# Sparse attention: the softmax divisor moves from the probabilities to the attention's output

## The diff under test

The exponentials in `p_a` stay unscaled: the multiplies on POOL and DVE and their two semaphores go, and the transposes wait for the exponentials alone. DVE takes the reciprocals of a unit's four sums in one instruction, into a new small tile `rc_pair`. After the values' matmuls, PE transposes eight reciprocal columns, each read as a broadcast of 64 or 128 columns, into the second bank of the same PSUM set, where they stand as rows repeated over the partitions of their head. ACT copies the product to `mixed` as before, and DVE then multiplies that part of `mixed` by the second bank, which drains the set.

```diff
-            def normalise_probabilities():
-                for v, (qb, g) in enumerate(a_units()):
-                    n = (qb + 1) * P
-                    for i in range(N_POOL):
-                        after(pool, rca_ready, 4 * v + i + 1)
-                        nc.gpsimd.tensor_scalar(p_a[:, g, i, 0:n], p_a[:, g, i, 0:n], rca[:, v % 2, i:i + 1], None, ALU.mult).then_inc(pa_pool, 1)
...
# ACT
-                        A(mixed[...], bank(ev)[:, 0:HALF]..., ACT.Copy).then_inc(drained_of(ev), 1)
+                        A(mixed[...], bank(ev)[:, 0:HALF]..., ACT.Copy).then_inc(va_copied, 1)
...
# DVE
-                def normalise(v, i):
-                    after(dve, exa_done, 4 * v + i + 1)
-                    if v >= 2 and i < N_POOL:
-                        after(dve, pa_pool, N_POOL * (v - 2) + i + 1)
-                    V.reciprocal(rca[:, v % 2, i:i + 1], sma[:, v % 2, i:i + 1]).then_inc(rca_ready, 1)
-                def scale_probabilities(v, i):
-                    after(dve, rca_ready, 4 * v + i + 1)
-                    V.tensor_scalar(p_a[:, g, i, 0:n], p_a[:, g, i, 0:n], rca[:, v % 2, i:i + 1], None, ALU.mult).then_inc(pa_dve, 1)
+                def invert_sums(v):
+                    qb, g = units[v]
+                    after(dve, exa_done, 4 * v + 4)
+                    if qb < NB - 2:
+                        wait_full(dve, ("VA", qb + 2))
+                    V.reciprocal(rc_pair[:, qb % 2, :, g], sma[:, v % 2, :]).then_inc(rca_ready, 1)
+                def scale_values(qb):
+                    job = ("VA", qb)
+                    after(dve, va_copied, NB - qb)
+                    part = mixed[:, 0:4, qb * P:(qb + 1) * P]
+                    V.tensor_tensor(part, part, bank(job)[:, HALF:T].rearrange("p (t q) -> p t q", q=P), ALU.mult).then_inc(drained_of(job), 1)
...
# DVE, after the score of head i of unit v
-                        if prev:
-                            normalise(*prev)
-                            if prev[1] >= N_POOL:
-                                scale_probabilities(*prev)
-                        prev = (v, i)
+                        if v and i == 1:
+                            invert_sums(v - 1)
+                        if i == 3 and held:
+                            scale_values(held.pop())
...
+                    elif ev[0] == "VA" and ev[1]:
+                        held.append(ev[1])
+                    elif ev[0] == "VA":
+                        scale_values(ev[1])
...
# PE
-                        after(pe, pa_pool, N_POOL * units.index((qb, g)) + N_POOL)
-                        after(pe, pa_dve, (4 - N_POOL) * (units.index((qb, g)) + 1))
+                        after(pe, exa_done, 4 * units.index((qb, g)) + 4)
...
+                        after(pe, rca_ready, 2 * (NB - qb))
+                        for i in range(4):
+                            for g in (1, 0):
+                                m = DH * g + DH
+                                ins = nc.tensor.transpose(dst[0:m, HALF + i * P:HALF + (i + 1) * P], rc_pair[:, qb % 2, i, g:g + 1].to_broadcast([P, m]), ident)
```

More of the change, by code:

```diff
@@ L246 @@
 SETS = 4
-N_POOL = 3
 FIRST_SEL = (B_HEADS - 1) * NB + 4
@@ L412, in program @@
         mxa, nba, sma, rca = (cst(n, [P, 2, 4]) for n in ("mxa", "nba", "sma", "rca"))
+        rc_pair = at("rc_pair", [P, 2, 4, 2], f32, TAB + 1920)
         qs, nqs = cst("qs", [P, NB]), cst("nqs", [P, NB])
@@ L439, in program @@
          dve_step, src_done, idx_done, exb_done, xm_done, kvhi_done, kvlo_done, qmhi_done, pthi_done, rcolm_ready, sum_pool, xm_out, ab_ready, rca_ready,
-         rstd_ready, exa_done, pa_pool, pa_dve, root_done, lam_step, ms_done, memn_done, out_read, nbm_ready, pm_ready,
+         rstd_ready, exa_done, va_copied, root_done, lam_step, ms_done, memn_done, out_read, nbm_ready, pm_ready,
          gate_c, conv_done, silu_done, ahi_done, alo_done, rsm_done, sum_done, phi_done, plo_done, product_done, first_kept, second_read, c12_read, c21_read, gate_done, ga_done, xraw_done, xsum_done, up_read, qhi_done, qlo_done, vb_read, v_out, idx_dma, idx_rest, qa_dma, probe_done, count_done, low_done, thr_done, halves_go,
@@ L444, in program @@
              "mem_dma", "dve_step", "src_done", "idx_done",
-             "exb_done", "xm_done", "kvhi_done", "kvlo_done", "qmhi_done", "pthi_done", "rcolm_ready", "sum_pool", "xm_out", "ab_ready", "rca_ready", "rstd_ready", "exa_done", "pa_pool", "pa_dve", "root_done", "lam_step", "ms_done",
+             "exb_done", "xm_done", "kvhi_done", "kvlo_done", "qmhi_done", "pthi_done", "rcolm_ready", "sum_pool", "xm_out", "ab_ready", "rca_ready", "rstd_ready", "exa_done", "va_copied", "root_done", "lam_step", "ms_done",
              "memn_done", "out_read", "nbm_ready", "pm_ready", "gate_c", "conv_done", "silu_done",
@@ L473, in program @@
             idx_done: len(SEL) * I_HEADS, exb_done: 2 * B_HEADS * NB, ab_ready: B_HEADS * NB, exa_done: 8 * NB,
-            pa_pool: 2 * N_POOL * NB, pa_dve: 2 * (4 - N_POOL) * NB, rca_ready: 8 * NB, root_done: 1, out_read: KC - 1, nbm_ready: 8, pm_ready: 8,
+            rca_ready: 2 * NB, va_copied: NB, root_done: 1, out_read: KC - 1, nbm_ready: 8, pm_ready: 8,
             gate_c: NF, conv_done: 2 * NF, silu_done: NF, scaled: NF - 1, ahi_done: FG[0], alo_done: FG[0], rsm_done: B_HEADS,
@@ L1072, in _ @@
                         nc.gpsimd.tensor_copy(mask_row[:, T - P:T], cmask).then_inc(mask_ready, 1)
-                        normalise_probabilities()
                     if OM <= n < OM + KC:
@@ L1346, in _ @@
                         qb = ev[1]
-                        A(mixed[:, 0:4, qb * P:(qb + 1) * P], bank(ev)[:, 0:HALF].rearrange("p (t q) -> p t q", q=P), ACT.Copy).then_inc(drained_of(ev), 1)
+                        A(mixed[:, 0:4, qb * P:(qb + 1) * P], bank(ev)[:, 0:HALF].rearrange("p (t q) -> p t q", q=P), ACT.Copy).then_inc(va_copied, 1)
                         if qb == 1:
@@ L1949, in _ @@
                 units = a_units()
-                def normalise(v, i):
+                def invert_sums(v):
                     qb, g = units[v]
-                    n = (qb + 1) * P
-                    after(dve, exa_done, 4 * v + i + 1)
-                    if v >= 2 and i < N_POOL:
-                        after(dve, pa_pool, N_POOL * (v - 2) + i + 1)
-                    V.reciprocal(rca[:, v % 2, i:i + 1], sma[:, v % 2, i:i + 1]).then_inc(rca_ready, 1)
-                def scale_probabilities(v, i):
-                    qb, g = units[v]
-                    n = (qb + 1) * P
-                    after(dve, rca_ready, 4 * v + i + 1)
-                    V.tensor_scalar(p_a[:, g, i, 0:n], p_a[:, g, i, 0:n], rca[:, v % 2, i:i + 1], None, ALU.mult).then_inc(pa_dve, 1)
+                    after(dve, exa_done, 4 * v + 4)
[7 more added lines that the diff above has]
+                    V.tensor_tensor(part, part, bank(job)[:, HALF:T].rearrange("p (t q) -> p t q", q=P), ALU.mult).then_inc(drained_of(job), 1)
                 def scale_head(h):
@@ L1969, in scale_head @@
                                     ALU.mult).then_inc(rsm_done, 1)
-                prev = None
+                held = []
                 for ev in a_events():
@@ L2000, in _ @@
                     elif ev[0] == "KV":
[L2001 to L2005, removed]
                         keep_memory(ev[1])
+                    elif ev[0] == "VA" and ev[1]:
+                        held.append(ev[1])
+                    elif ev[0] == "VA":
+                        scale_values(ev[1])
                     if ev == ("SA",) + units[-1] + (3,):
-                        normalise(*prev)
-                        scale_probabilities(*prev)
-                        prev = None
+                        invert_sums(len(units) - 1)
                 wait_full(dve, a_transposes(*units[-1])[-1])
@@ L2516, in _ @@
                                     wait_drained(pe, ("TA", qb, g, k))
-                                ins = M(dst[DH * g:DH * g + DH, 0:HALF], va[:, k, :], pt_a[:, 1 - g, k, :], start=(k == 0), stop=(k == qb))
+                                M(dst[DH * g:DH * g + DH, 0:HALF], va[:, k, :], pt_a[:, 1 - g, k, :], start=(k == 0), stop=(k == qb))
+                        after(pe, rca_ready, 2 * (NB - qb))
[3 more added lines that the diff above has]
+                                ins = nc.tensor.transpose(dst[0:m, HALF + i * P:HALF + (i + 1) * P], rc_pair[:, qb % 2, i, g:g + 1].to_broadcast([P, m]), ident)
                     ins.then_inc(full_of(ev), 1)
```

## The computation

```python
logits = jnp.einsum('bqhd,bqkd->bqhk', qa_b, k_sel, preferred_element_type=jnp.float32) * A_HEAD_DIM ** -0.5
logits = jnp.where(valid[:, :, None, :], logits, -jnp.inf)
p = jax.nn.softmax(logits, axis=-1)
return jnp.einsum('bqhk,bqkd->bqhd', p.astype(v_sel.dtype), v_sel)
...
mixed = jnp.concatenate([out_a.reshape(b, s, -1), out_b.reshape(b, s, -1)], axis=-1)
h = h + mixed @ w_out[l]
```

## Where the time went without the edit

| | |
|---|---|
| time, median of 3 runs | 3106.49 us (3104.66 to 3107.85) |
| profiled execution, its own time as the span from first to last instruction | 3103.8 us |
| PE, DVE, ACT, POOL busy over the span | 96%, 71%, 48%, 23% |
| PE busy in the stage of layer 0, 430 to 590 us | 146.0 of 160 us |
| DVE busy there | 112.8 us |
| ACT busy there | 99.4 us |
| POOL busy there | 89.3 us |
| granted TensorE clock, 450 to 470 us and 1960 to 1980 us | 0.83 |
| granted TensorE clock, rest of the stage in both layers | 1.00 |

### Profiler output for the unedited kernel

One profiled execution on the slowest core, in us unless ns is written; L12 is line 12 of the kernel. 1 busy time (PEld: TensorE's weight loads), 2 busy tenths in 40 slices (PEclk: granted clock), 3 DMA queues, 4 the chain that ended last, 5 costly groups with the idle time before them and its releaser, 6 DMA issues.

```text
span 3103.8 us, 40425 instructions
## 1 busy us (share of the span) xinstructions
PE 2971.4 (96%) x14952; PEld 2463.6 (79%) x14952; DVE 2197.9 (71%) x3593; ACT 1498.0 (48%) x2557; POOL 707.7 (23%) x390
## 2 busy tenths in 40 slices
PE   7998889999999999999999989899999999999998
PEld 5788886788887888888777978767888788888877
DVE  6677887442559989888548688763443899999783
ACT  6368866432444333344324788663332533334442
POOL 1122026322131222211221310552213222222021
PEclk9999999999999999999999999999999999999999
DMA  6553750433342222264344477104325222224542
GB/s 223 164 154 117 152 123 18 136 111 97 64 109 70 88 88 82 82 217 143 113 134 124 130 178 146 57 26 146 128 56 121 70 82 82 82 82 149 168 131 75
DMA packets 314050, 350.32 MB, mean 113 GB/s; under 512 B 21872, under 2 KB 244592, under 8 KB 313344
## 3 DMA queue, kind: packets, MB, share of 16 engines
q1 hardware_dynamic: 298912, 314.20, 34.6%
q0 software_dynamic: 6656, 16.78, 2.9%
q10 hardware_dynamic: 8288, 16.78, 1.6%
HBM read 270.04 MB, written 111.21 MB: 123 GB/s over the span
## 4 chain that ended last, share of the span: by engine, by line
PE 73%; DVE 11%; ACT 9%; issue 4%; DMA 3%; POOL 1%; SPq 0%; ACTq 0%; DVEq 0%; POOLq 0%
PE ps L2329 27%; PE ps L2593 8%; PE ps L2595 8%; PE ps L2594 8%; ACT above L1176 3%; PE ps L2364 3%; PE ps L2607 3%; PE ps L2608 3%; PE ps L2609 3%; PE ps L2517 2%; PE ps L2459 2%; PE ps L2510 1%; PE ps L2567 1%; PE ps L2396 1%; DMA h_t<-h_spill 1%
## 5 line engine op out<-in xcount | busy, mean ns | idle before, releaser
L1008 POOL TENSOR_TENSOR w_lo<-raw,w_hi 128x1024 fp32r<-128x1024 f32 (+4 forms) x124 | 267.3, 2163 | 847.8 <-ACT w_hi L1098 846.2
L2329 PE MATMUL ps<-xs_hi,w_hi 128*128 128x512 f32 (+2 forms) x1344 | 420.2, 394 | 14.2 <-POOL w_lo L1008 10.9
L2329 PE MATMUL ps<-xs_lo,w_hi 128*128 128x512 f32 (+2 forms) x1344 | 417.1, 392 | 0.0
L2329 PE MATMUL ps<-xs_hi,w_lo 128*128 128x512 f32 (+2 forms) x1344 | 416.9, 391 | 0.0
L2329 PEld LDWEIGHTS ps<-xs_hi,w_hi 128*128 128x128 f32 (+2 forms) x1344 | 250.8, 188 | 74.2 <-issue 15.2
L2329 PEld LDWEIGHTS ps<-xs_lo,w_hi 128*128 128x128 f32 (+2 forms) x1344 | 252.9, 188 | 55.7
L2329 PEld LDWEIGHTS ps<-xs_hi,w_lo 128*128 128x128 f32 (+2 forms) x1344 | 252.4, 188 | 55.4
L1052 POOL TENSOR_SCALAR p_a<-p_a,rca 128x1024 f32<-128x1024 f32 (+7 forms) x96 | 178.3, 1867 | 411.0 <-DVE rca L1956 410.8
L2593 PE MATMUL ps<-xs_hi,w_hi 128*128 128x512 f32 x672 | 262.8, 391 | 7.9 <-DVE w_lo L2173 4.4
L2595 PE MATMUL ps<-xs_hi,w_lo 128*128 128x512 f32 x672 | 262.2, 390 | 0.0
L2594 PE MATMUL ps<-xs_lo,w_hi 128*128 128x512 f32 x672 | 262.0, 390 | 0.0
(11 more groups left out here) (357 smaller groups left out, 6880.5 us busy)
## 6 DMA issues: line engine op xcount, KB each, us to landing
raw<-in_w_gu SPq DMA_DIRECT2D x48, 512.0 KB, 4.7
act_spill<-cv SPq DMA_DIRECT2D x44, 512.0 KB, 6.0
raw<-in_w_in SPq DMA_DIRECT2D x32, 512.0 KB, 5.3
qk_spill<-t_hi SPq DMA_DIRECT2D x24, 512.0 KB, 3.4
qk_spill<-t_lo SPq DMA_DIRECT2D x24, 512.0 KB, 3.7
k_b<-qk_spill SPq DMA_DIRECT2D x32, 384.0 KB
gate_e<-in_w_gu SPq DMA_DIRECT2D x20, 512.0 KB, 4.0
up_e<-in_w_gu SPq DMA_DIRECT2D x20, 512.0 KB, 5.3
```

The costliest lines, as they stand in the source:

```text
L1008: nc.gpsimd.tensor_tensor(w_lo[s][:, w], raw[s][:, w], w_hi[s][:, w].bitcast(f32), ALU.subtract).then_inc(lo_done, 1)
L2329: ins = M(dst[0:c, a:b], w[s][:, k * c:(k + 1) * c], xt[:, a:b], start=(at == 0 and w is w_hi and part == 0), stop=(at == kc - 1 and w is ...
```

## A guess before measuring

PE, DVE and ACT were taken to bound one another, with POOL off the chain. Per layer 8.2 + 1 + 2 - 8 = 3 us, 6 us in all, gave 3112 us, range 3098 to 3125.

## Timing with the edit

Run time went up by 0.60%.

The change makes the kernel slower: 3126.72 us (3124.07 to 3130.07, four runs), beside 3105.68 us for the kernel before (four runs). The ratio is 1.0060, with a 95% interval of 1.0048 to 1.0072, which is 15 to 22 us.

The account below looks back on a forecast made before the run.

Parts of the forecast that it names:

- its own sum: Per layer, transposes 8.2 plus hold 1 plus stage end 2 minus DVE's freed time 8: 3 us, 6 us in all.
- the hold: Values' PSUM set stays held until DVE has multiplied, put at 1 us a layer.
- DVE's freed time: Some 20 us of DVE's time come free; 8 us a layer lie on the chain, mostly around the first units.
- Transposes: PE gets eight transposes behind every product, on the chain each time: eight blocks of 1.02 us, 8.2 us a layer.
- The end of the stage: DVE stands in the last product's multiply before its subtractions, so the copy and reload behind come later: 2 us.
- the reload of h_t: At the stage's end, the reload comes later behind DVE's last multiply; part of the 2 us term.
- POOL's multiplies gave nothing of their own: POOL isn't on the chain; its 89.3 us of multiplies leave with next to no gain of their own.

Follow-up runs that it names:

- the relief alone: Changed kernel without the added transposes and values' multiply, set drained by ACT's copy, the 32 short reciprocals kept: 3096.48 us, 0.9971 of the kernel before.

## Looking back

### Why the prediction had the direction right and the size too small

The main cause of the slowdown is the transposes of the reciprocal columns: 64 a layer were put on PE's path. Without them alone the changed kernel took 1.0018 of the kernel before (3111.5 us), instead of 1.0060 of it (3126.7 us): 13 of some 19 us, 8 to 18 by the intervals. The prediction said slower, by 6 us, at 3112 us; the time came out just above its upper bound of 3125 us. The direction wasn't luck, since the transposes, its largest cost, were on PE's path at nearly the price it gave; but its own sum was a small rest of large terms, and it gave slower by over 0.2% a chance of only 0.45.

The stage of the first layer, from PE's first score to the output projection, grew from 156.36 to 165.65 us, 9.3 us, where the sum had 3. The step that failed most is the price of the hold, the second term below: 1 us assumed, 4.8 us measured. The credit for DVE's freed time, the fourth, was too large by 2.3 us. The four terms, by what the runs showed:

- Transposes, predicted at 8.2 us a layer by eight blocks of 1.02 us: 7.2 us. With them left out the stage took 158.50 us instead of 165.65. Each block stands 1.02 us on the chain, as predicted, and about an eighth of that would otherwise have been spent waiting.
- The set held until DVE has multiplied, predicted at 1 us: 4.8 us. With the set drained by ACT's copy the stage took 160.81 us instead of 165.65, and the kernel 3118.3 us. This is the term that was most mis-sized. The multiply stands in DVE's order behind the fourth head's score, so the set is free only 1.8 us after that score could begin; PE comes round to it after eight transposes, 1.0 us, and waits for the rest. The prediction named the hold but didn't follow the order of the four sets. In the changed kernel's trace PE waits 5.0 us a layer for that multiply. Whether an earlier place for the multiply in DVE's order would have been enough was not run.
- The end of the stage, predicted at 2 us: 2.9 us. The mechanism was right. DVE's three early subtractions came to stand behind the last multiply, and PE waited 2.6 us for the first of them. With them put ahead of the multiply the wait was gone, and the projection followed the last product after 2.60 us instead of 5.48. The whole stage of that kernel is only 1.1 us shorter (164.52 us), because its front took 1.8 us longer at a lower clock (last section), and its time, 3121.2 us, is not clear of noise; so the 2.9 us stand on the trace of this place alone. The chain went through the subtractions, not through the reload of h_t that the prediction also named.
- DVE's freed time, predicted to give back 8 us: 5.7 us. With nothing but the relief left, and the short reciprocals, the stage took 150.66 us instead of the 156.36 before, and the kernel 3096.5 us instead of 3106.9. DVE was busy for 14 us less a layer, but its wait for PE's scores went from 23.3 to 33.3 us. The place was right in part: 3.1 of the 5.7 us came back ahead of the first product, but at an equal granted clock only 1.3 to 1.4 of these 3.1 us remain (last section). This run doesn't tell DVE's relief from POOL's: both were gone in it, so that POOL's multiplies gave nothing of their own, as the prediction held, is not shown.

The terms measured one by one give 7.2 + 4.8 + 2.9 - 5.7 = 9.2 us, and the stage grew by 9.3 us, so nothing large is left over in it. The times agree less sharply: 13 + 8 + 5.6 less 9 to 10 is 16 to 18 us, where the change cost 15 to 22. The multiply itself wasn't the cost: it took 683 ns where 0.6 us was assumed from ACT's copy, and with the set drained early it still took 688 ns while the hold was gone. The Trainium skill, "VectorE: DVE Perf Modes", section on the TRN2 errata, gives a 32-bit add of two tensors of N columns (N + 151) / 0.96 ns, 691 ns for 512; this multiply, with one operand in PSUM, agrees within about 1%, at 683 ns.

### What to carry to other kernels

Work moved off engines with idle time onto the engine that the others wait for is paid nearly in full: here 178 us less on POOL and 28 us less on DVE, by themselves, were worth 9 to 10 us, and 16 us of transposes on PE cost 13. Where buffers go round in a fixed order, price a longer hold by asking which job claims that buffer next and when, not by the length of the added instruction. And when an instruction is put into an engine's order, look at what used to run ahead there while that instruction's input was still being made.

### What the runs showed of the hardware that was not expected

TensorE's granted clock falls in the front of the stage in most of the traces, where DVE is busy nearly all the time and PE is not, and how long it stays down differs between kernels. Windows of 5 us (us, busy of PE, PEld, DVE, ACT and POOL, then granted clock, DMA share, GB/s), first the kernel before, then the kernel after, then the one with the subtractions first, then the one with the relief alone:

```profile
450.00:455.00 5.00, 2.94 (x16) 2.31 (x15) 5.00 (x10) 3.06 (x6) 5.00 (x2) 0.68 0.00 0
455.00:460.00 5.00, 5.00 (x31) 5.00 (x30) 3.06 (x4) 4.55 (x6) 4.63 (x2) 0.64 0.02 3
```

```profile
450.00:455.00 5.00, 3.43 (x17) 3.03 (x18) 4.51 (x6) 3.75 (x6) 0.00 (x0) 0.66 0.00 0
455.00:460.00 5.00, 5.00 (x47) 5.00 (x46) 1.52 (x2) 3.48 (x4) 0.00 (x0) 1.00 0.03 11
```

```profile
450.00:455.00 5.00, 3.07 (x15) 2.67 (x16) 4.72 (x7) 3.54 (x6) 0.00 (x0) 0.68 0.00 0
455.00:460.00 5.00, 5.00 (x32) 5.00 (x31) 1.23 (x1) 3.91 (x4) 0.00 (x0) 0.64 0.01 3
```

```profile
450.00:455.00 5.00, 1.85 (x15) 1.62 (x16) 5.00 (x9) 2.02 (x3) 0.00 (x0) 1.00 0.00 0
```

The clock has two levels, 1.2 and 2.4 GHz, and a mean of 0.66 over such a window is a mix of both. In the first three kernels PE had been busy for 2.7 to 3.5 of the 5 us ahead of the windows in which it fell (445 to 450 us). With the relief alone it stayed at 1.00 from 440 to 465 us, though PE was busy for only 1.85 us of the window shown.

A short fall cost nothing that shows: the front of the stage, to the first product, took 44.07 us with one low window (the kernel after) and 43.99 us with none (the relief alone). The kernel with the subtractions first has the changed kernel's work up to here, yet its second window is still low, and its front took 45.82 us; in layer 1, where two windows are low again (0.52 and 0.80), it took 45.40 us. The kernel before, with the same two low windows, took 47.11 and 46.80 us. So with the clock low in two windows in both, the relief gives 1.3 to 1.4 us of the 3.1 us by which the front became shorter, and the other 1.4 to 1.8 us go with how long the clock stayed low. Whether the relief itself keeps the clock from staying low is open: the kernel with the subtractions first has the relief too, and its clock stayed low in both layers.
